# Two reordered mixer loops, feed-forward weights converted to bf16 in DRAM during the mixer, and the first feed-forward input taken through the mixer's x path

## The chip, the cores and the metric

The kernel runs on the 8 cores of one Trainium2 chip. Each core handles one half (4096 tokens) of one of four sequences; the cores do not talk to each other. The metric is the device time of the slowest core in microseconds (us), median of several runs. The engines of a core, in the names of the profile: PE (matrix products; PEld is its weight load), DVE (VectorE), ACT (ScalarE), POOL (GpSimd) and SP (SyncE, which here only issues DMAs). Each executes its own list in order; they meet at semaphores.

## What is computed

One transformer block with two mixers and a gated feed-forward:

```python
h = rmsnorm(x, norm_pre_mix);  proj = h @ w_in            # 1024 -> 4360
aq, ak, av, mq, mk, mv, mo, mi, mf, gates = split(proj)
attn_out = sliding_window_attention(rope(aq), rope(ak), av, sinks)   # window 128
mqk = silu(causal_depthwise_conv(cat(mq, mk), width 4))
cell = mlstm_chunkwise(mqk.., mv, mi, mf)                 # chunks of 128, running state C, n, m
mlstm_out = sigmoid(mo) * head_rmsnorm(cell)
merged = sigmoid(g_a) * (attn_out @ w_attn) + sigmoid(g_m) * (mlstm_out @ w_mlstm)
x = x + rmsnorm(merged @ w_out, norm_post_mix)
gate, up = split(rmsnorm(x, norm_pre_ffn) @ w_ffn_in)      # 1024 -> 2 x 2816
x = x + rmsnorm((silu(gate) * up) @ w_ffn_out, norm_post_ffn)
```

## The kernel before

The program has two blocks with a barrier between them. The **mixer block** works in steps of 256 tokens (two chunks of 128, numbered g; a step's number is s or t). Its **prefix half** (steps up to NP = 16) runs over the first 4096 tokens of the sequence only to build the mLSTM state (a core with the first half of a sequence does the same work on zeros). Its **main half** (s = 16 to 33) computes all outputs; in a step, PE works for chunk pair t (attention, cell), projects for u = t + 1, merges branches for v = t - 1 and does the output projection for w = t - 2. Each engine's order inside a step is written out by hand in `pe_mix`, `sp_mix`, `act_mix`, `dve_mix` and `pool_mix`. PSUM tiles are taken by PE in rotation from six banks (`take`), so a tile also waits until the one six places back has been read; two more banks are kept for `num` and `out`.

The path of x: SP loads a chunk into one of three buffers xb, ACT sums its squares (`square_x`, L729), POOL makes the inverse root (`rstd_x`, L1337), DVE scales (`head`, L979, tile h_sb), PE transposes (`turn_h`, L297) and ACT evicts to hT (L737). Then come the projections (`group`, L284): `proj_kvg` (keys, values, gate inputs; 8 columns of them in the prefix), `proj_tok` (MV, MO, q) and `proj_mqk`, which DVE convolves (`conv`, L1066 and L1068) and ACT and DVE activate (`tanh_c`, `silu`). The decay path: `log_f` (ACT), `cumsum` (PE), `alpha` (DVE), `turn_ab` (PE, L342), `running_max` (DVE, eight small operations, most dependent, L1032 to L1043), `decay` (ACT), `to_spread` (DVE), `spread` (PE), `log_w` (DVE), `exp_w` (ACT), `weigh_v` (POOL, L1352, tile Vp), `state_in` (PE, L365), `state` (DVE, L1089). In the main half `cell_scale` (POOL, L1412 to L1421) makes the factors of the head norm, `cell_out` (DVE) applies them, `turn_mo` and `turn_ao` (PE, L395) transpose; `scale_out` (DVE, L1168) and `residual` (POOL, L1446) finish chunk w; `rope_q` (DVE, L987) and `add_q` (POOL, L1364) prepare q for `turn_qk` (PE, L321). `scale_out` and `rope_q` share the tile rsq, so `rope_q` waits for `residual`.

The mixer's weights come as f32 through four stage buffers: 44 loads after the first ones are cast on POOL (`cast`, L1325 to L1329), three per step of the prefix.

The **feed-forward block** works in 8 tiles of 512 tokens: 22 pairs of gate and up groups (L1736, 8 matmuls each), then 8 groups of 22 for the output (L1779, f_Wfo), all taken by PE back to back. The input of a tile is loaded from out again (f_xh), normalised and transposed (L1744); for the first tile this happens at the start of the block. Its weights, 33 pieces, are DMAs issued by POOL that read f32 and write bf16 (L1688).

## Time and profile before

| | us |
|---|---|
| median of 3 runs (2459.2 to 2461.5) | 2461.3 |
| the profiled execution | 2485.9 |
| its span, slowest core (7) | 2484.3 |
| span of core 2 in it | 2453.8 |
| spans of all cores | 2448.5 to 2484.3 |

| stage on core 2 | from, to | length |
|---|---|---|
| start | 0 to 42.2 | 42.2 |
| prefix, steps 1 to 15 by hT's eviction | 42.2 to 353.2 | 311.0 |
| seam and first two main steps | 353.2 to 504.4 | 151.2 |
| main half, 12 steps | 504.4 to 1289.6 | 785.2 |
| last steps of the mixer | 1289.6 to 1452.1 | 162.5 |
| to the first feed-forward matmul | 1452.1 to 1493.1 | 41.0 |
| first feed-forward tile up to the last wait for weights | 1493.1 to 1600.4 | 107.3 |
| rest | 1600.4 to 2453.8 | 853.4 |

The rows below are those of one stage, engine or line at a time. Busy times of PE overlap (a matmul's record is longer than the distance to the next one), so its waits are the safer reading. Of a wait, the row names the engine and tile that ended it.

### The profile page before, as it was taken

The numbers are of one execution on the slowest core, as the hardware profiler recorded it, in microseconds if no ns is written. First come the engines' busy times: TensorE is split into PE (matmuls) and PEld (weight loads), VectorE is DVE, ScalarE is ACT, GpSimd is POOL, SyncE is SP. The second block draws the span as 40 slices with busy tenths as digits, with TensorE's granted clock in tenths as the row PEclk, the third lists the DMA queues.
The fourth block names the chain that finished last, engine by engine and source line by source line (L and its number), as shares of the span: only waits on it lengthen the run. The fifth ranks groups of instructions, "written<-read, shape, count | busy, mean of one in ns | idle before, by whom it ended". The sixth has DMA issues, their size and how long they took to land. (4 is left out here: it accounts for less than half of the span.)

```text
span 2484.3 us, 44986 instructions; the slowest of 8 cores (2448.5 to 2484.3 us)
## 1 busy us (share of the span) xinstructions
PE 2139.5 (86%) x13801; PEld 1215.2 (49%) x13801; DVE 994.7 (40%) x2391; ACT 842.2 (34%) x1907; POOL 999.4 (40%) x1502
## 2 busy tenths in 40 slices
PE   3666666888999899988889965889999999999998
PEld 2333343555666556665666642334444444444443
DVE  4445545655555655555565421212121222212121
ACT  3444444444444434444444312212121222222111
POOL 4766524566555555566665633220202020111102
PEclk9777787899789987899999987989999999999999
DMA  6444321111101111111111119931202020202101
GB/s 190 132 133 119 124 62 37 37 54 54 48 17 54 54 54 45 54 54 52 45 37 36 35 52 189 156 96 44 85 18 94 9 96 16 92 26 77 43 26 52
DMA packets 77544, 167.51 MB, mean 67 GB/s; under 512 B 8192, under 2 KB 36352, under 8 KB 77184
## 3 DMA queue, kind: packets, MB, share of 16 engines
q1 hardware_dynamic: 51440, 147.32, 18.4%
q0 software_dynamic: 25872, 17.30, 5.6%
q8 instruction: 120, 1.97, 0.3%
q14 instruction: 112, 0.92, 0.1%
HBM read 148.35 MB, written 33.55 MB: 73 GB/s over the span
## 5 line engine op out<-in xcount | busy, mean ns | idle before, releaser
L1736 PE MATMUL PS<-f_h2T,f_Wfi 128*128 128x512 bf16 x2816 | 615.9, 380 | 3.3 <-DMA f_Wfi<-w_fi 1.9
L1736 PEld LDWEIGHTS PS<-f_h2T,f_Wfi 128*128 128x128 bf16 x2816 | 274.5, 98 | 330.9 <-issue 7.5
L284 PE MATMUL PS<-hT,Wi 128*128 128x256 bf16 (+1 forms) x2816 | 374.8, 290 | 0.0
L284 PE MATMUL PS<-Wi,hT 128*128 128x512 bf16 (+2 forms) x1800 | 341.2, 336 | 35.6 <-ACT hT L737 34.9
L1779 PE MATMUL PS<-f_Wfo,f_actT 128*128 128x512 bf16 x1408 | 311.6, 383 | 18.6 <-DMA f_Wfo<-w_fo 18.6
L284 PEld LDWEIGHTS PS<-hT,Wi 128*128 128x128 bf16 x2816 | 286.7, 104 | 77.1 <-issue 18.5
L1850 DVE TENSOR_TENSOR f_actT<-f_sg,PS 128x512 bf16<-128x512 bf16 x176 | 120.8, 686 | 452.9 <-PE PS L1736 414.2
L284 PEld LDWEIGHTS PS<-Wi,hT 128*128 128x128 bf16 x1800 | 150.0, 104 | 179.1 <-issue 116.4
L1779 PEld LDWEIGHTS PS<-f_Wfo,f_actT 128*128 128x128 bf16 x1408 | 138.3, 98 | 190.6 <-issue 27.5
L1813 ACT ACTIVATE f_sg<-PS 128x512 bf16<-128x512 f32 x176 | 104.4, 597 | 364.9 <-PE PS L1736 364.9
L1861 DVE SCALAR_TENSOR_TENSOR f_r<-PS,f_yst,f_gains 128x512 f32<-128x512 f32 x64 | 45.1, 746 | 308.6 <-POOL f_yst L1701 308.6
L1693 POOL TENSOR_SCALAR f_hst<-f_hst 128x1 f32<-128x1 f32 x32 | 7.0, 217 | 374.6 <-ACT f_junk L1791 374.6
L1699 POOL TENSOR_TENSOR f_yst<-f_yst 128x1 f32<-128x1 f32 x32 | 6.2, 192 | 366.1 <-ACT f_junk L1828 366.1
L1068 DVE SCALAR_TENSOR_TENSOR cacc<-PS,convw_s,cacc 128x256 f32<-128x256 f32 x288 | 139.2, 483 | 32.3 <-DVE cacc L1068 0.9
L1431 POOL TENSOR_TENSOR mergedT<-prb 128x256 bf16<-128x256 f32 x128 | 100.7, 788 | 107.6 <-DVE prb L1156 107.5
L770 ACT ACTIVATE tg<-PS 128x512 bf16<-128x512 f32 x128 | 75.8, 592 | 193.2 <-PE PS L284 193.0
L1828 ACT ACTIVATE f_junk<-PS 128x512 bf16<-128x512 f32 x64 | 38.2, 597 | 300.2 <-PE PS L1779 300.2
L1352 POOL TENSOR_TENSOR Vp<-mvb,ew 128x516 bf16<-128x516 bf16 x64 | 67.1, 1048 | 173.4 <-ACT mvb L743 164.0
L284 PE MATMUL PS<-Wo,mergedT 128*128 128x512 bf16 x512 | 126.3, 404 | 10.4 <-DVE rsq L1168 6.9
L297 PE MATMUL PS<-idb_s,h_sb 128*128 128x128 bf16 x512 | 48.8, 252 | 99.5 <-DVE h_sb L979 99.5
L1156 DVE SCALAR_TENSOR_TENSOR prb<-tg,PS 128x512 f32<-128x512 bf16 x128 | 86.8, 679 | 37.9 <-PE PS L284 18.7
L297 PEld LDWEIGHTS PS<-idb_s,h_sb 128*128 128x128 bf16 x512 | 39.7, 116 | 110.4 <-issue 108.2
(169 smaller groups left out, 3088.8 us busy)
## 6 DMA issues: line engine op xcount, KB each, us to landing
xb<-xp SPq DMA_DIRECT2D x32, 512.0 KB, 5.4
xb<-xm SPq DMA_DIRECT2D x32, 512.0 KB, 5.2
xr<-xm SPq DMA_DIRECT2D x32, 512.0 KB, 5.6
out<-xr SPq DMA_DIRECT2D x32, 512.0 KB, 3.2
f_xh<-out SPq DMA_DIRECT2D x32, 512.0 KB, 6.3
f_xr<-out SPq DMA_DIRECT2D x32, 512.0 KB, 4.1
out<-f_xr SPq DMA_DIRECT2D x32, 512.0 KB, 2.8
f_Wfi<-w_fi POOLq DMA_DIRECT2D x22, 512.0 KB, 28.4
```

Source lines behind the costliest of these rows:

```text
L284: ins = e.matmul(out_ap, lhsT=l, rhs=r, start=(i == 0), stop=(i == n - 1))
L297: ins = e.transpose(B[:, k * 128:(k + 1) * 128], h_sb[g % 2][:, k * 128:(k + 1) * 128], idb[:])
L770: e.activation(out=tg[i % 2][:], in_=P[:, 0:2 * T1], func=AF.Tanh, scale=0.5).then_inc(f, 1)
L1068: ins = STT(out=y, in0=P[:, 1 + j:1 + j + T1], scalar=convw[:, m, j:j + 1], in1=y, op0=ALU.mult, op1=ALU.add)
L1156: STT(out=pr[i % 2], in0=tg[i % 2][:], scalar=1.0, in1=P[:, :], op0=ALU.add, op1=ALU.mult).then_inc(f, 1)
L1352: TT(out=Vp[g % 2][:, :, 0:129], in0=mvb[g % 2][:, :, 0:129], in1=bc(ew[t % 2][:, 0, c * 4:c * 4 + 4], 2, 129), op=ALU.mult).then_inc(vp_d ...
L1431: TT(out=mergedT[:, ob, :], in0=pr[i % 2][:, 0:T1], in1=pr[i % 2][:, T1:2 * T1], op=ALU.add).then_inc(mg_done, 1)
L1736: ins = e.matmul(RING[u % NR], lhsT=l, rhs=r, start=(i == 0), stop=(i == n - 1))
L1779: ins = e.matmul(RING[u % NR], lhsT=actT[:, jb, c * 128:(c + 1) * 128], rhs=Wfo[:, jb, nh * 512:(nh + 1) * 512], start=(jb == 0), stop=(jb ...
L1813: e.activation(out=sg[jb % 2][:], in_=RING[u % NR], func=AF.Silu).then_inc(rfree[u % NR], 1)
L1850: e.tensor_tensor(out=actT[:, jb, :], in0=sg[jb % 2][:], in1=RING[u % NR], op=ALU.mult).then_inc(rfree[u % NR], 1)
L1861: e.scalar_tensor_tensor(out=r2[nh], in0=RING[u % NR], scalar=yst[:, g % 8, 3:4], in1=gains2[:, 1, nh * 512:(nh + 1) * 512], op0=ALU.mult, ...
```

## The change

1. **Prefix order.** On all engines the parts of a step stand in another order; `cumsum`, `turn_ab`, `alpha`, `log_f` and `running_max` are now those of step t itself rather than of s + 1, at the step's end, and `state_in`/`state` of the second chunk go to the next step. `square_x` writes its unused output elsewhere and no longer waits for PE. Two weight loads are cast per step; the last eight of the 44 in the first main step.
2. **Main order.** All five lists are reordered.
3. **`cell_scale` split.** Two DVE operations (`cell_floor`) replace four small ones and an addition on POOL.
4. **Weights.** In main steps 17 to 27 POOL issues three DMAs per step that convert one piece each from f32 to bf16, DRAM to DRAM (w_bf). Mixer and feed-forward weights share one SBUF tensor, arena. SP loads the pieces with plain DMAs, six of them before the mixer's end, in a part of arena that w_out does not use.
5. **First feed-forward h.** Chunks 64 to 67 of the x path are the first four blocks of out, scaled by the gain, transposed and evicted in steps 31 and 32; the feed-forward reads them from hT.
6. **Start.** x is loaded ahead of the constants.

```diff
+    w_bf = nc.dram_tensor("w_bf", [NJB + NJB // 2, 128, 2048], BF16, kind="Internal").ap()
...
+        w_fi_v = w_fi.rearrange("(kc p) n -> p kc n", p=128)
+        w_fo_v = w_fo.rearrange("(jb p) n -> p jb n", p=128)
+        arena = es.enter_context(nc.sbuf_tensor("arena", [128, 8 * 2 * DFF + NJB * D], BF16))
+        hTr = es.enter_context(nc.sbuf_tensor("hT", [128, 3, 8, HL + T1], BF16))
+        hT = [hTr[:, i, :, :] for i in range(3)]
+        Wfi = arena[:, 0:8 * 2 * DFF].rearrange("p (k n) -> p k n", k=8)
+        Wfo = arena[:, 8 * 2 * DFF:8 * 2 * DFF + NJB * D].rearrange("p (k n) -> p k n", k=NJB)
+        wpieces = []
+        for q in range(NJB // 2):
+            for half in range(2):
+                c0 = half * DFF + q * 256
+                wpieces.append((Wfi[:, :, c0:c0 + 256], w_fi_v[:, :, c0:c0 + 256], 8))
+        for q in range(NJB // 2):
+            wpieces.append((Wfo[:, 2 * q:2 * q + 2, :], w_fo_v[:, 2 * q:2 * q + 2, :], 2))
+        NPC = len(wpieces)
+
+        def half_copy(i):
+            return w_bf[i].rearrange("p (a b) -> p a b", a=wpieces[i][2])
+
+        EARLY = 6
+        NX = 2 * NT
+
+        def load_w(e, i):
+            if i >= NW:
+                e.wait_ge(w2_in[i % NW], 16 * (i // NW))
+            e.dma_start(out=wpieces[i][0], in_=half_copy(i)).then_inc(w2_in[i % NW], 16)
+
+        def x_slot(g):
+            return g % 3 if g < NX + 2 else g - NX - 1
+
...
-                k = min(left, -(-NL // (NP + 2)))
+                k = min(left - 8, 2)
                 load_at[s] = (NL - left, NL - left + k)
                 left -= k
+            load_at[NP] = (NL - left, NL)
...
+                    if a:
+                        turn_h(2 * t)
                     if b:
                         turn_mk(2 * s)
+                    if a:
+                        turn_h(2 * t + 1)
+                    if s > 0:
+                        state_in(2 * s - 1)
...
+                    if s + 3 == NT:
+                        e.wait_ge(h_done, NX)
+                        e.dma_start(out=xb[0][:], in_=gains_d[:, 1, :]).then_inc(gf_in, 16)
+                    if s + 3 < NT + 2:
                         load_x(2 * s + 6)
...
+                    if s == NT + 1:
+                        e.wait_ge(wb_out, 16 * NPC)
+                        for ob in (6, 7):
+                            for kind in ("X", "Y"):
+                                b, u = at[kind, NT - 1, ob]
+                                e.wait_ge(full[b], u + 1)
+                        for i in range(EARLY):
+                            load_w(e, i)
...
+                def cell_floor(g):
+                    m = g - 2 * NP
+                    t, c = divmod(g, 2)
+                    r = nsc[:, m % 2, :]
+                    e.wait_ge(n_ssq, m + 1)
+                    e.wait_ge(e1_done, t - NP + 1)
+                    if m >= 2:
+                        e.wait_ge(t2_done, m - 1)
+                    after(TT(out=r, in0=nst[:, m % 2, 4:8], in1=e1q[t % 2][:, c * 4:c * 4 + 4], op=ALU.max))
+                    STT(out=r, in0=r, scalar=128.0 * EPS, in1=nst[:, m % 2, 0:4], op0=ALU.mult, op1=ALU.add).then_inc(c_var, 1)
...
+                    if nx:
+                        head(2 * nx)
+                    if a and not main:
+                        conv(t, 3)
+                    if a:
...
+                def convert(i):
+                    if i < NPC:
+                        e.dma_start(out=half_copy(i), in_=wpieces[i][1]).then_inc(wb_out, 16)
+
                 def cell_scale(g):
                     m = g - 2 * NP
                     t, c = divmod(g, 2)
                     r = nsc[:, m % 2, :]
-                    e.wait_ge(n_ssq, m + 1)
-                    e.wait_ge(e1_done, t - NP + 1)
-                    for h in range(4):
-                        ins = TS(out=r[:, h:h + 1], in0=nst[:, m % 2, 4 + h:5 + h], scalar1=e1q[t % 2][:, c * 4 + h:c * 4 + h + 1], scalar2=128.0 * EPS, op0=ALU.max, op1=ALU.mult)
-                    after(ins)
-                    after(TT(out=r, in0=r, in1=nst[:, m % 2, 0:4], op=ALU.add))
+                    e.wait_ge(c_var, m + 1)
...
+                    if s == NP:
+                        for j in range(load_at[s][0], load_at[s][0] + 4):
+                            cast(j)
                     if o:
                         rstd_o(2 * w + 1)
+                        residual(2 * w + 1)
+                    if s + 2 < NT + 2:
+                        rstd_x(2 * s + 4)
+                    if a:
+                        add_k(2 * u)
+                    if NP < s < NT:
+                        convert(3 * (t - NP - 1))
                     if b:
                         cell_scale(2 * t)
-                    if o:
-                        residual(2 * w + 1)
-                    if a:
-                        add_k(2 * u)
+                    if a:
...
+            def h2_part(ti, c):
+                if ti % 2:
+                    return h2T1[:, :, c * 128:(c + 1) * 128]
+                return hTr[:, 2 * (c // 2), :, HL + (c % 2) * 128:HL + (c % 2) * 128 + 128]
+
+            def h2_cols(ti, k):
+                if ti % 2:
+                    return h2T1[:, k, :]
+                return hTr[:, 0:3:2, k, HL:HL + T1]
...
+                            if ti == 0 and c:
+                                for i in range(W_AT[c - 1], W_AT[c]):
+                                    load_w(e, i)
```

The order in three places. The names read as before (L numbers are those of each kernel); arena stands for Wi, mqkT, h_sb, Vp, pT and others in the kernel after.

PE in the prefix, one step of before: transposes of h_sb (L297), MV (128x512), cumsum (L335), kvg (128x8), state_in (L365), turn_ab (L342), mqk (128x260).

```order
L297 MATMUL PS<-idb_s,h_sb 128x128 x8
L284 MATMUL PS<-Wi,hT 128x512 x8
L335 MATMUL PS<-lfp,trif_s 128x8
L297 MATMUL PS<-idb_s,h_sb 128x128 x8
L284 MATMUL PS<-Wi,hT 128x8 x16
L365 MATMUL PS<-Vp,ktm 64x129 x4
L342 MATMUL PS<-idf_s,ab 4x128 x4
L284 MATMUL PS<-Wi,hT 128x512 x8
L284 MATMUL PS<-hT,Wi 128x260 x8
L365 MATMUL PS<-Vp,ktm 64x129 x4
L284 MATMUL PS<-hT,Wi 128x260 x8
L348 MATMUL PS<-Rm,onesf_s 128x8
```

And after (L344 are the transposes of h, L402 turn_mk, L412 state_in, L382 cumsum, L389 turn_ab):

```order
L389 MATMUL PS<-idf_s,ab 4x128 x4
L344 MATMUL PS<-idb_s,arena 128x128 x8
L402 MATMUL PS<-idb_s,arena 128x128 x2
L344 MATMUL PS<-idb_s,arena 128x128 x8
L412 MATMUL PS<-arena,ktm 64x129 x4
L331 MATMUL PS<-arena,hT 128x8 x8
L402 MATMUL PS<-idb_s,arena 128x128 x2
L331 MATMUL PS<-arena,hT 128x8 x8
L331 MATMUL PS<-hT,arena 128x260 x8
L395 MATMUL PS<-Rm,onesf_s 128x8
L396 MATMUL PS<-Rm,sel_s 128x12
L331 MATMUL PS<-arena,hT 128x512 x8
```

The first row, turn_ab, closes the step before; cumsum is the row ahead of it. Both transposes now open the step, and MV stands behind the first mqk instead of between the transposes.

POOL in a main step, before: rstd_o's end, cell_scale (L1412 to L1421), residual, add_k, merge_add, rstd_x, add_q (L1364).

```order
L1439 TENSOR_TENSOR ost<-ost,nhalf 128x1
L1412 TENSOR_SCALAR nsc<-nst,e1q 128x1 x4
L1414 TENSOR_TENSOR nsc<-nsc,nst 128x4
L1415 TENSOR_TENSOR nsc<-nsc,nhalf 128x4
L1421 TENSOR_SCALAR T2g<-tmo,nsc 128x128 x4
L1446 TENSOR_TENSOR xr<-xr,rsq 128x512 x2
L1358 TENSOR_TENSOR qkr<-rsk 128x128 x2
L1431 TENSOR_TENSOR mergedT<-prb 128x256
L1337 TENSOR_SCALAR xrs<-xst 128x1
L1338 TENSOR_TENSOR xrs<-xrs,nhalf 128x1
L1364 TENSOR_TENSOR qkr<-rsq 128x2x4x64
```

After (L1554 residual, L1446 and L1447 rstd_x, L1467 add_k, L1516 a conversion, L1523 and L1529 what is left of cell_scale, L1473 add_q):

```order
L1547 TENSOR_TENSOR ost<-ost,nhalf 128x1
L1554 TENSOR_TENSOR xr<-xr,rsq 128x512 x2
L1446 TENSOR_SCALAR xrs<-xst 128x1
L1447 TENSOR_TENSOR xrs<-xrs,nhalf 128x1
L1467 TENSOR_TENSOR qkr<-rsk 128x128
L1516 DMA w_bf<-w_fi 1024x1x256
L1523 TENSOR_TENSOR nsc<-nsc,nhalf 128x4
L1529 TENSOR_SCALAR T2g<-tmo,nsc 128x128 x4
L1473 TENSOR_TENSOR qkr<-rsq 128x2x4x64
L1505 TENSOR_TENSOR arena<-Cst,fs 128x4x129
```

residual has moved ahead of cell_scale, add_q directly behind it, and conversions stand between.

SP at the seam of the blocks, before: the last stores and loads of the mixer, then the feed-forward.

```order
L652 DMA xr<-xm 128x1024 x2
L657 DMA out<-xr 128x1024 x2
L1551 UNCONDITIONAL_BRANCH
L1865 UNCONDITIONAL_BRANCH
L1643 DMA f_idb<-idb 128x128
L1644 DMA f_gains<-gains 128x2048
L1649 DMA f_xh<-out 128x1024 x4
L1654 DMA f_xr<-out 128x1024 x2
L1649 DMA f_xh<-out 128x1024 x4
```

After:

```order
L708 DMA xr<-xm 128x1024 x2
L163 DMA arena<-w_bf 128x8x256 x6
L713 DMA out<-xr 128x1024 x2
L1672 UNCONDITIONAL_BRANCH
L1956 UNCONDITIONAL_BRANCH
L1759 DMA f_idb<-idb 128x128
L1760 DMA f_gains<-gains 128x2048
L1770 DMA f_xr<-out 128x1024 x2
L1765 DMA f_xh<-out 128x1024 x2
L163 DMA arena<-w_bf 128x8x256 x12
L1765 DMA f_xh<-out 128x1024
L163 DMA arena<-w_bf 128x8x256 x4
```

The four loads of the first tile's h are gone, and weight pieces (L163) are issued here instead of on POOL, six of them before the last two stores.

## Rows read from the trace of the kernel before

**Rows 1.** Cores: span, mean granted clock of PE.

```profile
core 2: 2453.8 us, clock 0.931
core 7: 2484.3 us, clock 0.911
```

**Rows 2.** Windows, core 7, two main steps: length, busy by engine, clock, DMA.

```profile
638.20:710.30 72.10, 68.38 (x494) 43.96 (x493) 38.56 (x98) 28.98 (x76) 39.39 (x66) 0.80 0.14 46
...
1122.00:1187.40 65.40, 58.43 (x494) 39.90 (x493) 39.19 (x99) 28.98 (x77) 39.73 (x66) 0.97 0.15 51
```

**Rows 3.** Windows, core 2, by stage: PE, PEld, DVE, ACT, POOL busy, clock, DMA.

```profile
0.00:42.20 42.20, 7.29 (x58) 5.41 (x59) 15.91 (x48) 10.06 (x16) 7.50 (x23) 1.00 0.71 200
42.20:353.20 311.00, 194.05 (x1336) 115.76 (x1336) 157.35 (x495) 148.23 (x270) 196.05 (x183) 0.75 0.38 121
...
397.30:447.00 49.70, 34.13 (x269) 20.05 (x268) 29.41 (x87) 23.06 (x62) 26.87 (x48) 0.81 0.15 47
...
504.40:1289.60 785.20, 703.12 (x5906) 479.86 (x5904) 467.66 (x1166) 347.99 (x913) 478.44 (x781) 0.97 0.15 49
...
1600.40:2453.80 853.40, 844.38 (x4044) 388.12 (x4044) 178.56 (x242) 184.82 (x354) 127.45 (x208) 0.99 0.15 54
```

**Rows 4.** Waits of PE, core 2, 15 prefix steps: total us, times, longest.

```profile
PE PS L297 <- DVE h_sb L979: 66.1, 15, 5.2
PE PS L284 <- ACT hT L737: 30.7, 15, 2.2
PE PS L365 <- POOL Vp L1352: 19.6, 14, 1.7
```

**Rows 5.** Waits of PE, core 2, 12 main steps.

```profile
PE PS L321 <- POOL qkr L1364: 21.0, 12, 1.8
PE PS L395 <- DVE rsq L989: 17.9, 12, 1.8
PE PS L335 <- DVE prb L1156: 15.8, 12, 1.5
PE PS L417 <- DVE prb L1156: 11.3, 17, 0.9
PE PS L427 <- ACT hT L737: 7.2, 12, 0.7
PE PS L365 <- POOL Vp L1352: 5.0, 12, 0.4
```

**Rows 6.** Groups by line, DVE, core 2, prefix: busy, mean ns, idle before.

```profile
L1068 DVE SCALAR_TENSOR_TENSOR cacc<-PS,convw_s,cacc 128x256 f32<-128x256 f32 x90 | 43.5, 484 | 10.1 <-DVE cacc L1068 0.5 <-DVE cacc L1066 0.5
```

**Rows 7.** Groups by line, POOL, core 2, prefix: two kinds of casts.

```profile
L1325 POOL TENSOR_SCALAR Wi<-xr,gpre_s 128x512 bf16<-128x512 f32 x24 | 40.6, 1706 | 0.0
...
L1329 POOL TENSOR_SCALAR Wo<-xr 128x1024 bf16<-128x1024 f32 x4 | 11.5, 2881 | 0.0
```

**Rows 8.** Timeline, POOL, core 2, a main step: start, length.

```profile
1117.48 2.50 POOL L1446 TENSOR_TENSOR xr<-xr,rsq 128x512 f32<-128x512 f32 x2
```

**Rows 9.** Timeline, core 2, between the blocks.

```profile
1461.08 0.10 POOL L1675 MEMSET f_nhalf<- 128x1 f32 x1 [3.02 <-POOLq L1551]
...
1475.85 1.01 PE L1744 MATMUL PS<-f_idb,f_h 128*128 128x128 bf16 x8 [23.70 <-DVE f_h L1837]
...
1493.11 3.15 PE L1736 MATMUL PS<-f_h2T,f_Wfi 128*128 128x512 bf16 x7 [1.37 <-ACT f_h2T L1796]
```

**Rows 10.** First feed-forward tile, core 2: PE's wait, a window, POOL's DMA issues.

```profile
PE PS L1779 <- DMA f_Wfo<-w_fo: 18.1, 9, 3.0
...
1565.00:1600.40 35.40, 17.50 (x68) 6.14 (x66) 2.22 (x4) 2.80 (x4) 2.86 (x4) 0.68 1.01 156
...
1461.81 3.82 POOL L1688 DMA_DIRECT2D f_Wfi<-w_fi  x4 [0.64 <-POOL f_nhalf L1675]
...
1507.59 3.58 POOL L1688 DMA_DIRECT2D f_Wfi<-w_fi  x4
```

**Rows 11.** Timeline, SP, core 2: the first load of x.

```profile
8.60 0.43 SPq L618 DMA_DIRECT2D xb<-xp  x1
```

More of the change, by code:

```diff
@@ L163, in build_program @@
             xrs = sb("xrs", [128, 4], F32)
-            h_sb = [sb("h_sb%d" % i, [128, D], BF16) for i in range(2)]
-            hT = [sb("hT%d" % i, [128, 8, HL + T1], BF16) for i in range(3)]
             rsk = [sb("rsk%d" % i, [128, 2, 128], F32) for i in range(2)]
@@ L502, in pe_mix @@
                         proj_mqk(t, 2)
+                    if 0 <= s + 1:
+                        spread(s + 1)
+                    if main:
+                        turn_qk(2 * t)
                     if b:
-                        state_in(2 * s + 1)
+                        proj_tok("MV", 2 * s, C_MV)
                     if a:
                         proj_mqk(t, 3)
-                    if main:
+                    if b:
+                        proj_tok("MV", 2 * s + 1, C_MV)
+                        state_in(2 * s)
+                    if a:
+                        cumsum(t)
+                        turn_ab(t)
+                    if s == NP - 1:
+                        state_in(2 * s + 1)
+                    if t == NP - 1 or main:
                         turn_qk(2 * t + 1)
-                    if 0 <= s + 1:
-                        spread(s + 1)
                 for s in range(NP, NT + 2):
@@ L558, in pe_mix @@
                         turn_qk(2 * u)
+                    if c:
+                        branches(v, 2)
                     if b:
@@ L661, in sp_mix @@
                 load_x(1)
+                for dst, src in consts:
+                    e.dma_start(out=dst[:], in_=src).then_inc(const_in, 16)
                 for i in range(1, NSTG):
@@ new lines, in dve_mix @@
+                    if a:
+                        conv(t, 2)
+                    if s + 1 >= 0:
+                        log_w(s + 1)
+                    if nx:
+                        head(2 * nx)
+                    if a and not main:
+                        conv(t, 3)
+                    if a:
+                        alpha(t)
+                    if main:
+                        silu(t, 1)
+                        conv(t, 3)
+                    if nx:
+                        head(2 * nx + 1)
@@ L1243, in dve_mix @@
                         scale_out(2 * w + 1)
-                    if b:
-                        norm(2 * t)
                     if c:
                         merge(v, 0)
+                    if a:
+                        conv(u, 0)
+                    if b:
+                        cell_floor(2 * t)
+                    if s + 2 < NT + 2:
+                        head(2 * s + 4)
+                    if a:
+                        rope_q(2 * u)
+                        silu(u, 0)
+                    if c:
+                        merge(v, 1)
                     if b:
@@ L1465, in pool_mix @@
                     nx = s + 3 if s + 3 <= NP else (NP + 1 if s == NP - 1 else None)
+                    j0, j1 = load_at[s]
+                    if main:
+                        add_k(2 * t)
+                        add_q(2 * t)
+                        add_k(2 * t + 1)
+                    if nx:
+                        rstd_x(2 * nx)
+                    if j0 < j1:
+                        cast(j0)
                     if b:
@@ L1477, in pool_mix @@
                         weigh_v(2 * s + 1)
-                    if main:
-                        add_q(2 * t)
-                    if nx:
-                        rstd_x(2 * nx + 1)
+                    for j in range(j0 + 1, j1):
+                        cast(j)
                     if main:
                         add_q(2 * t + 1)
-                    for j in range(*load_at[s]):
-                        cast(j)
                 floor_w(NP)
@@ L1709, in tail @@
                                         in1=r2[nh], op=ALU.add).then_inc(y_new, 1)
-                pn = 4
-                for i in range(pn):
-                    load_w(i)
-                for c in range(NS):
-                    head(c)
                 for ti in range(NT2):
```

496 lines of the change are left out of this document (238 added, 258 removed).

## The prediction

> **How the page is read.** The medians come first, then the spans of the cores. The median of the runs is 2461.3 us; the profiled execution took 2485.9 us, of which 2484.3 is the span of core 7. Core 2 needed 2453.8 in the same execution [rows 1]. The 30 us between them are no other work: where core 7 was granted 0.80 of the clock a step took 72.1 us, where it was granted 0.97 it took 65.4 [rows 2]. So I read waits and make the sum on core 2, and subtract it from the profiled 2485.9 and then, unchanged, from the median (24.6 less): I assume that the 0.8 stretches come as often after the change as before.
>
> **What bounds the kernel now.** The table of stages [rows 3] shows four different regimes. In the prefix half (15 steps in 311.0 us, 20.7 each) no engine is near full: PE 62% by a busy time that overlaps, VectorE 51%, ScalarE 48%, GpSimd 63%, clock 0.75. Nothing is saturated, so a chain through the in-order engines sets the period. In the main half (12 steps in 785.2, 65.4 each) PE is busy 90% at 0.97. In the feed-forward after its first tile (853.4 us) PE is at 99% and clock 0.99: only fewer or shorter matmuls would help there, and the change brings neither. Between lies a hole. The waits of PE tell which chain: in the prefix it waited 66.1 us for h_sb, 30.7 for hT's eviction, 19.6 for Vp, 116.4 in all, 7.8 a step [rows 4]; in the main half the six rows sum to 78.2 us, 6.5 a step [rows 5].
>
> **Prefix half.** Before, both `head` calls stand last on VectorE, behind two convolutions and two silus, and PE's next step begins with `turn_h`, which needs them; that is the 4.4 us a step of h_sb. PE then did `MV` and `cumsum` ahead of the second `turn_h`. After, one head stands ahead of the last convolution and one right behind `alpha`, both `turn_h` open the step, and everything that waits on GpSimd (`MV`, `state_in`) comes last; `state_in(2s+1)` has moved into the next step. `cumsum` and `turn_ab` close the step, so that `running_max` runs while PE transposes. Walking the new order round by the rows: PE's part that is not a wait is 20.7 - 7.8 = 12.9 us. Of the three waits h_sb goes (both heads are done when PE gets there), about 1 us of hT stays, since the second `kvg` still needs an eviction that starts at the end of `turn_h`, and some 0.2 of Vp; I add 0.9 for the new places where PE can stand (`cumsum` behind the log on ScalarE, `turn_ab` behind `alpha`, which is now behind the last convolution). That is 15.0, 5.7 less. The floor is VectorE: 157.35/15 = 10.5 us busy, 0.7 a step of idle inside the convolutions [rows 6], and about as much inside `running_max`, so 12 and with hand-overs 13.2: the best case is 7.5 a step. GpSimd has two weight loads a step to cast where it had three (2 x 1.706 us for one of w_in [rows 7]), 3.4 less out of 13.1 busy, and isn't in the way. The other bound is a gain of 2.7 a step: PE's 12.9 us were measured at a mean clock of 0.75 [rows 3], and grow by some 3 us if the denser step is granted less. Taken: 15 x 5.7 = 86, bounds 40 and 112.
>
> **The seam.** The reordering helps the last two prefix steps too, by my estimate 5 us together. The first main step, 49.7 us now, pays: the eight pieces of w_out are left for it, 2.88 us each to cast [rows 7], 23 us more on GpSimd, which was busy 26.9 of 49.7 [rows 3]; that just fills it, and four of them stand ahead of `cell_scale`. I put it at 3 longer. Net 2 saved, bounds -8 and 8.
>
> **Main half.** The largest waits are one chain: GpSimd does `cell_scale`, then `residual` of the step before last (2.50 us for the pair [rows 8]), only then may `rope_q` reuse rsq, and only then `add_q` runs; PE waits 21.0/12 = 1.75 us a step for that product at `turn_qk` and 1.5 for rope's PSUM bank [rows 5]. The change puts `residual` ahead of `cell_scale`, `rope_q` ahead of `cell_out`, and replaces the four small GpSimd operations of `cell_scale` by two on VectorE. `cumsum` (15.8 us in the row, 1.3 a step) now stands behind `scores_T`; `scores` (11.3) behind the next `turn_h` and `MV`. Walking the new order with six PSUM banks in rotation, I find PE held at: `scores(2t+1)` until the second convolution frees its bank, 0.6; `scores_T(2t+1)` until `causal`, 0.4; `spread` behind `norm`, 0.5; `turn_mo`, 0.4. That is 1.9 in the place of 6.5, and 0.8 of the lower clock that followed the long waits comes back: 5.4 a step. Thirteen full steps give 70; the step ahead of them 4, the first one past them 3. Sum 77; bounds 2 a step (28) and 8 a step (110). Three conversion DMAs a step cost GpSimd 0.95 us each to issue (3.82 for four [rows 10]), hidden as long as GpSimd is not the bound: it is busy 478.4/12 = 39.9 of 65.4 [rows 3], and becomes 40.4 of 60.
>
> **The hole between the halves.** The first feed-forward instruction on GpSimd starts at 1461.08, the first feed-forward matmul at 1493.11; in between PE waits 23.70 us at a stretch for the loads of f_xh and what follows them [rows 9]. After, these four blocks are normalised and transposed in the last main steps and the first six weight pieces land under the last `proj_out`, so the first matmul can start just behind the barrier: 32.0 saved, bounds 22 and 33. What is late next is the weights.
>
> **First tile.** PE waited 18.1 us nine times for f_Wfo, while the clock was 0.68 in that stretch [rows 10], some 4 us more. Before, each 0.5 MB piece was read as 1 MB of f32 and cast on its way. After, 27 pieces, 14.2 MB, are left at the barrier; at the 200 GB/s of the first 42 us [rows 3] that is 71 us, with 3 MB of blocks ahead of them 86, and they are needed over some 80. They go as plain copies, so I take the waits as gone: 22 saved, bounds 8 and 23. The first 20 or so matmuls run at 1.2 GHz as before.
>
> **Start.** x is loaded ahead of the constants (8.60 us before [rows 11]), but the weights and constants still have to land: 3 saved, bounds 0 and 6.
>
> **Sum.** 86 + 2 + 77 + 32 + 22 + 3 = 222. The profiled execution would take 2485.9 - 222 = 2264, the median 2461.3 - 222 = 2239.
>
> **Rivals.** (a) The waits change names. An in-order engine with a new order gets new stalls that reading does not show; half of the gain in both loops, 43 and 38 in place of 86 and 77, and 40 in place of 54 at the hole: 222 - 96 = 126 saved, 2335. For it: every engine is in order and 60% busy, so each early item holds the next. Against it: the walk above found none of over 1 us. (b) All waits go: prefix 112, main 110, the rest 64: 2175. Against it: VectorE's floor and the 8 casts. (c) The clock. On core 7 a step at 0.80 took 6.7 us more than one at 0.97 [rows 2]; were the denser main half granted 0.8 throughout, its 16 steps would lose 16 x 6.7 = 107 and the median be 2346. Against it: the feed-forward keeps PE at 99% for 853 us at 0.99. The Trainium skill (TensorE: Matmul & The Clock Gate, the note on the peak-current limiter in Part 1) says that a third core with dense matmuls brings the whole die to 13/16 of the clock for as long as the load lasts; by it this rival would be the rule, and the 0.99 of the feed-forward, with eight cores at work, disagrees with it. (d) Slower. If GpSimd does not issue a conversion in 0.95 us but is held while it builds and places 1024 rows in DRAM, the main half is bound by it: it has 60 - 40.4 + 2.9 = 22 us of room a step, 7.5 for each of three issues. To eat the whole gain of 222 in eleven steps takes 20 us a step more, some 14 us an issue; at 20 us an issue it is (60 - 22) x 11 = 418 slower than forecast, 2657. The four issues of 3.82 us speak against it. (e) That the conversion or the early load doesn't take place: not open, as the code has them.
>
> The Trainium skill (DMA: Bandwidth & Descriptors, the section SWDGE vs HWDGE vs iDMA) says that descriptors of GpSimd's DMAs are written into SBUF by GpSimd itself, and that VectorE can lock it out there in its two-port mode. By that rule rival (d) would have a cause, but four issues beside a busy VectorE in the feed-forward took 3.58 us, the idle ones 3.82 [rows 10].
>
> **Chances.** The forecast (2195 to 2290) 0.63; (a) 0.19; (b) 0.07; (c) 0.07; (d) 0.04. The likeliest is 2239. The range reaches below the forecast by a part of (b) and up to (a), which leaves out some 2 in 10: 2185 to 2335. 0.2% either way is what a measurement can tell from no change; no case but (d) comes near it or beyond, so faster 0.95, same 0.01, slower 0.04.
>
> **What would show it.** Evictions of hT on ScalarE 15.0 apart in the prefix and 60 in the main half; h_sb no longer first among PE's waits in the prefix; `turn_qk` gone from its list in the main half; the first feed-forward matmul within 1 us of the first feed-forward instruction; no wait for f_Wfo. It is wrong if a prefix step stays above 18 us, if a conversion's issue takes over 3 us on GpSimd, or if the main half shows a clock of 0.8 on most cores.

## The result, and the profile after

The kernel after takes 2184.6 us (2183.4 to 2184.8) where the kernel before took 2461.3: 0.8877 of it, 95% interval 0.8857 to 0.8897, 277 us less. The forecast was 2239, 222 less, with a range from 2185 up. The profiled execution took 2183.4 us, its cores 2174.5 to 2181.9. In a fourth execution one whole die ran at a clock of 0.81 to 0.82 and it took 2528.4 us; such executions are left out of every number here.

The core lines, as in [rows 1], and core 7's window of one main step, as in [rows 2]:

```profile
core 2: 2174.5 us, clock 0.976
...
core 7: 2181.9 us, clock 0.972
```

```profile
514.00:571.10 57.10, 56.47 (x501) 38.98 (x496) 37.84 (x102) 29.01 (x78) 39.98 (x60) 1.00 0.42 86
```

On every core the clock is 1.00 in the main half and 0.99 or more in the feed-forward; the stretches at 0.80 did not come. So the profiled executions differ by more (302.5 us) than the medians (277); core 2, which had no such stretch before either, gives 2453.8 - 2174.5 = 279.3, and the comparison is made on it. The windows of core 2 after, with the columns of [rows 3]: the start, 15 prefix steps, the first main step, 12 main steps, the whole feed-forward.

```profile
0.00:39.40 39.40, 9.75 (x66) 6.54 (x66) 13.93 (x47) 10.24 (x16) 6.23 (x20) 0.87 0.80 219
39.40:246.00 206.60, 156.71 (x1315) 100.89 (x1329) 154.41 (x496) 144.90 (x268) 165.15 (x174) 0.91 0.51 156
280.20:336.50 56.30, 32.22 (x265) 19.61 (x268) 31.64 (x91) 21.87 (x61) 48.47 (x46) 0.82 0.31 98
392.30:1075.90 683.60, 670.66 (x5821) 467.61 (x5904) 454.04 (x1212) 344.16 (x914) 468.29 (x690) 1.00 0.38 82
1238.50:2174.50 936.00, 924.01 (x4388) 423.44 (x4448) 198.51 (x268) 207.46 (x389) 130.18 (x216) 0.99 0.21 69
```

| stage, core 2 | before | after | saved | forecast |
|---|---|---|---|---|
| start | 42.2 | 39.4 | 2.8 | 3 |
| prefix, 15 steps | 311.0 | 206.6 | 104.4 | 86 |
| seam and first two main steps | 151.2 | 146.3 | 4.9 | 2 + 4 |
| main half, 12 steps | 785.2 | 683.6 | 101.6 | 12 x 5.4 = 65 |
| last steps, to the last mixer matmul | 162.5 | 153.3 | 9.2 | 5 + 3 |
| from there to the first feed-forward matmul | 41.0 | 9.3 | 31.7 | 32 |
| feed-forward | 960.7 | 936.0 | 24.7 | 22 |

Five terms came within 3 us. The two loops gave 55 us more than forecast, nearly the whole miss of 57 on this core (279.3 against 222). A prefix step takes 13.8 us (forecast 15.0), a main step 57.0 (60.0). PE's waits in the prefix, which answer to [rows 4]:

```profile
PE PS L331 <- ACT hT L818: 12.6, 28, 1.2
PE PS L389 <- DVE ab L1113: 11.9, 15, 3.3
PE PS L395 <- DVE Rm L1138: 10.1, 12, 1.2
PE PS L412 <- POOL arena L1461: 8.0, 8, 1.8
PE PS L344 <- DVE arena L1066: 3.3, 1, 3.3
PE PS L412 <- DVE Cst L1176: 1.4, 8, 0.2
```

h_sb (arena, L1066) is left once; with two small rows all waits are 48.5 us, where three rows had 116.4. For the main half, [rows 5] leave out a seventh wait of the kernel before, the first row here; the other three are those of the kernel after:

```profile
PE PS L388 <- DVE rsq L1168: 3.6, 13, 0.3
...
PE PS L466 <- DVE cacc L1155: 4.0, 12, 0.4
PE PS L444 <- DVE mo_out L1243: 3.3, 12, 0.5
PE PS L331 <- DVE rsq L1268: 0.5, 2, 0.2
```

That is 7.8 us in place of 81.8, and `turn_qk` waits for nothing. So in both loops the saving is larger than the waits that went: 104.4 against 67.9, and 101.6 against 74.0. The rest, some 36 and 28 us, is time in which PE works. The windows show it too: PE's busy time for the same work fell from 194.1 to 156.7 and from 703.1 to 670.7 (some 5 us of the second fall are 85 matmuls that the record of core 2 lacks; core 0, with 5908, has 675.4), and the clock rose from 0.75 to 0.91 and from 0.97 to 1.00. The first feed-forward matmuls and the issue of a conversion on GpSimd:

```profile
1238.47 23.74 PE L1835 MATMUL PS<-hT,arena 128*128 128x512 bf16 x96 [9.29 <-PEq L1672]
...
L1516 POOL DMA_DIRECT2D w_bf<-w_fi x22: 853/868/1039, 349.7 to 755.0; - x22
```

After the barrier's 9.29 us PE runs without a wait for weights ([rows 9, 10]); an issue takes 0.87 us in the middle (forecast 0.95).

### The profile page after: what moved, and what is told of

It is laid out like the page before. It is cut to its first block and busy times, and to the rows that moved or that the text cites. A ratio compares the mean times of both kernels' runs of the same rounds, so it can differ in the third digit from the quotient of the medians.

```text
span 2181.9 us, 45069 instructions; the slowest of 8 cores (2174.5 to 2181.9 us)
## 1 busy us (share of the span) xinstructions
PE 2027.0 (93%) x13801; PEld 1167.7 (54%) x13801; DVE 982.5 (45%) x2455; ACT 832.9 (38%) x1906; POOL 962.3 (44%) x1342
## 5 line engine op out<-in xcount | busy, mean ns | idle before, releaser
L331 PE MATMUL PS<-hT,arena 128*128 128x256 bf16 (+1 forms) x2816 | 348.3, 275 | 0.5 <-DVE arena L1054 0.5
L331 PE MATMUL PS<-arena,hT 128*128 128x512 bf16 (+2 forms) x1800 | 309.0, 314 | 15.2 <-ACT hT L818 13.2
L1835 PE MATMUL PS<-hT,arena 128*128 128x512 bf16 x1408 | 309.9, 380 | 9.4 <-PEq L1672 9.4
L1835 PE MATMUL PS<-f_h2T,arena 128*128 128x512 bf16 x1408 | 306.5, 379 | 0.0
L1877 PE MATMUL PS<-arena,f_actT 128*128 128x512 bf16 x1408 | 305.2, 379 | 0.0
L331 PEld LDWEIGHTS PS<-hT,arena 128*128 128x128 bf16 x2816 | 274.3, 99 | 54.5 <-issue 6.6
L1835 PEld LDWEIGHTS PS<-hT,arena 128*128 128x128 bf16 x1408 | 134.8, 96 | 176.9 <-issue 13.4
L1877 PEld LDWEIGHTS PS<-arena,f_actT 128*128 128x128 bf16 x1408 | 137.8, 98 | 166.1
L1835 PEld LDWEIGHTS PS<-f_h2T,arena 128*128 128x128 bf16 x1408 | 137.3, 98 | 163.3
L331 PEld LDWEIGHTS PS<-arena,hT 128*128 128x128 bf16 x1800 | 146.0, 101 | 130.4 <-issue 39.3
L331 PE MATMUL PS<-arena 128*128 128x256 bf16 x1024 | 132.7, 273 | 0.0
L331 PE MATMUL PS<-arena,mergedT 128*128 128x512 bf16 x512 | 119.0, 387 | 10.6 <-DVE rsq L1268 7.3
```

The lines of the kernel that those rows point to most:

```text
L331: ins = e.matmul(out_ap, lhsT=l, rhs=r, start=(i == 0), stop=(i == n - 1))
L1835: ins = e.matmul(RING[u % NR], lhsT=l, rhs=r, start=(i == 0), stop=(i == n - 1))
L1877: ins = e.matmul(RING[u % NR], lhsT=actT[:, jb, c * 128:(c + 1) * 128], rhs=Wfo[:, jb, nh * 512:(nh + 1) * 512], start=(jb == 0), stop=(jb ...
```

## The experiments

Times are medians. Most runs change one thing in the kernel after or in the kernel before, and in all but one two theories were set against each other ahead of it. A step is the distance of hT's evictions on ScalarE, and windows and waits are those of core 2. PE's part beside the waits is the length of a window less all of PE's waits in it.

| kernel | us | of the kernel before (95%) | what changed |
|---|---|---|---|
| after | 2184.6 | 0.888 (0.886 to 0.890) | |
| heads_last | 2259.6 | 0.918 (0.916 to 0.919) | after, heads last |
| resid_last | 2261.7 | 0.919 (0.918 to 0.921) | after, residual behind cell_scale |
| cell_pool | 2219.2 | 0.900 (0.898 to 0.902) | after, cell_floor on GpSimd |
| cum_early | 2183.1 | 0.883 (0.872 to 0.893) | after, cumsum ahead of scores_T |
| hold_q | 2266.6 | 0.922 (0.920 to 0.924) | after, GpSimd held 5 us a step |
| hold_fill | 2250.8 | 0.917 (0.913 to 0.921) | hold_q and 12 idle matmuls a step |
| convert2 | 2220.4 | 0.903 (0.902 to 0.905) | after, conversions twice |
| early0 | 2197.9 | 0.894 (0.892 to 0.896) | after, no early weights |
| before_heads | 2457.1 | 0.998 (0.998 to 0.999) | before, heads earlier |
| before_resid | 2437.3 | 0.990 (0.989 to 0.992) | before, residual first |
| before_fill | 2450.3 | 0.996 (0.995 to 0.998) | before, 12 idle matmuls a prefix step |
| act_cast | 2180.8 | 0.887 (0.885 to 0.888) | after, 8 casts on ScalarE |
| cast_fill2 | 2168.9 | 0.883 (0.882 to 0.884) | 8 casts on ScalarE and idle matmuls |

**The heads, undone in after and done alone in before.**

```diff
-                    if nx:
-                        head(2 * nx)
                     if a and not main:
                         conv(t, 3)
...
-                    if nx:
-                        head(2 * nx + 1)
                     if a:
                         silu(t, 2)
...
                         running_max(t)
+                    if nx:
+                        head(2 * nx)
+                        head(2 * nx + 1)
```

> The kernel after, with one thing undone: in the prefix both head calls stand last on VectorE again. Theory A (the place of the heads carries the prefix gain, by the wait and by the clock that falls with it): a prefix step goes from 13.8 us to 16.5 to 18, PE waits for h of the next step some 3 us a step, the mean granted clock of the prefix falls from 0.91 to below 0.85, and the total grows by 40 to 60 us, to about 2235. Theory B (the other moves, cumsum and turn_ab at the step's end and both transposes first, carry it): under 10 us more, 2185 to 2195.

> The kernel before with the two head calls of the prefix moved ahead alone, one ahead of the last convolution and one behind it. Undone in the kernel after, this cost 4.6 us a prefix step. Theory A (the place of the heads is worth that by itself): 45 to 70 us less, mean clock of the prefix above 0.85. Theory B (the rest of the old order, running_max early and cumsum between the transposes, gives part of it back as waits for other tiles): 10 to 40 us less.

Undone, a prefix step takes 18.3 us and the total grows by 75, more than theory A said: the clock falls to 0.74, and PE waits for h again. Done alone, it gives 4 us, less than either theory. First the window of heads_last's 15 prefix steps and PE's waits in it, then the waits of before_heads:

```profile
42.60:317.80 275.20, 193.28 (x1333) 123.95 (x1334) 156.82 (x494) 141.63 (x267) 154.56 (x170) 0.74 0.33 116
...
PE PS L344 <- DVE arena L1066: 62.6, 16, 4.4
PE PS L389 <- DVE ab L1113: 11.5, 15, 2.7
PE PS L331 <- ACT hT L818: 7.8, 16, 0.9
```

```profile
PE PS L335 <- ACT lfp L786: 53.5, 16, 3.9
PE PS L284 <- ACT hT L737: 31.6, 17, 2.2
PE PS L365 <- POOL Vp L1354: 21.7, 16, 1.7
PE PS L297 <- DVE h_sb L979: 10.5, 15, 2.2
```

In heads_last the 15 steps are 68.6 us longer than in the kernel after, but the waits grew only from 48.5 to 81.9. The other 35 us are PE's part beside the waits, for the same matmuls: 12.9 us a step, as in the kernel before, where the kernel after has 10.5.

In before_heads the wait for h_sb falls from 66.1 to 10.5 us and comes back a little later: `cumsum`, between the two transposes, waits 53.5 us for the logarithm. So the parts of the new prefix order don't add up: the heads alone are worth 4 us, all the rest without them 36 (311.0 against 275.2), both together 104. That `cumsum` at the step's end is the part of the rest that counts is read from this wait; it was not run alone. This is rival (a) of the prediction, at work in half of the change.

**residual ahead of cell_scale, the same both ways.**

```diff
                         rstd_o(2 * w + 1)
-                        residual(2 * w + 1)
...
                         cell_scale(2 * t)
+                    if o:
+                        residual(2 * w + 1)
```

> The kernel after, with one thing undone: in the main half GpSimd does cell_scale and only then residual of chunk 2w+1, as before. Theory A (the chain that the prediction named as the largest wait): PE waits 1 to 1.7 us a step for qkr again, 16 steps, 15 to 27 us more in all, 2200 to 2212. Theory B (slack elsewhere in the new order covers it): under 4 us more.

> The kernel before with one row order of the change alone: residual of chunk 2w+1 ahead of cell_scale on GpSimd in the main half. Undone in the kernel after, the same order cost 5.8 us a step. Theory A (the parts add up): 4 us a step or more are gained here too, 60 us or more in all. Theory B (the order matters so much there only because rope_q stands ahead of cell_out on VectorE in the kernel after; here the gain is at most the 1.75 us that PE waits for qkr, part of it taken up by the next wait): 5 to 20 us less, 2441 to 2456.

Undone, a main step takes 62.8 us in place of 57.0, and the total grows by 77, three times theory A; done alone in before, 63.7 in place of 65.4 and 24 us in all, a little over theory B. The reason for the difference is in VectorE's timeline of resid_last, a step from 894.6 us, `rope_q` and then `cell_out`:

```profile
922.38 0.69 DVE L1074 TENSOR_TENSOR rsq<-PS,csb 128x512 f32<-128x512 f32 x1 [5.39 <-POOL xr L1554]
...
924.58 0.75 DVE L1243 TENSOR_TENSOR mo_out<-T2g,PS 128x256 bf16<-128x256 bf16 x2
```

PE then waits for mo_out and not for qkr as I had expected; its wait and the window, 12 steps of resid_last:

```profile
PE PS L444 <- DVE mo_out L1243: 56.5, 12, 5.0
...
393.00:1146.90 753.90, 696.49 (x5905) 481.88 (x5904) 448.42 (x1212) 344.25 (x914) 466.79 (x690) 0.96 0.32 74
```

After the change `rope_q` stands ahead of `cell_out`, and it waits for `residual`; with `residual` behind `cell_scale` all of VectorE's list stands 5.39 us. The order of one engine is the condition for that of another.

**cell_floor on GpSimd, cumsum's place.** cell_pool puts the four small operations and the addition of `cell_scale` back on GpSimd and drops `cell_floor`; cum_early moves one line of PE's list.

```diff
                         turn_mk(2 * t + 1)
+                    if a:
+                        cumsum(u)
+                    if b:
                         scores_T(2 * t + 1)
-                    if a:
-                        cumsum(u)
```

> The kernel after, with one thing undone: cell_floor is gone from VectorE and its work is four small operations and an addition on GpSimd again, ahead of the root in cell_scale. Theory A (it shortens a chain on which PE stands, to mo_out): 0.5 to 1 us a half step on 32 chunks, 10 to 25 us more, waits for mo_out longer. Theory B (it only frees GpSimd, which is no bound): under 4 us either way.

> The kernel after with cumsum of the main half ahead of scores_T(2t+1) again, as before. Theory A (there it takes a PSUM bank out of turn, and PE waits 1.3 us for merge to free it, as before): 0.5 to 1.3 us a step, 8 to 20 us more. Theory B (the place counts only together with the rest of the old order, or six banks in rotation are free early enough now): within 3 us.

cell_pool is some 35 us slower (theory A, and above its bounds): a main step takes 58.7 us, and the wait for mo_out is 24.7 us in 12 steps where it was 3.3, at a clock still of 1.00. cum_early changes nothing (2183.1; theory B): in the new order `cumsum` does not wait for a bank in its old place either, where it waited 1.3 us a step before [rows 5].

**What a wait costs beside its length.** hold_q adds work on GpSimd ahead of `add_q` (the first three lines), hold_fill has that and adds PE work in the wait that follows from it.

```diff
+                    if a and b:
+                        for i in range(4):
+                            after(TT(out=scr[:, 0:4], in0=scr[:, 4:8], in1=scr[:, 4:8], op=ALU.pow))
                     if a:
                         add_q(2 * u)
...
                     P, B, f = take(("qkT", g))
+                    if g > 2 * NP and g % 2 == 0:
+                        for i in range(12):
+                            e.matmul(P[:, 0:512], lhsT=idb[:], rhs=Wi[:, i % 8, C_MV:C_MV + 512], start=True, stop=True)
```

> The kernel after with GpSimd held for some 5 us (four powers of 128x4, 1.04 us each and their gaps) ahead of the first add_q of each main step. Theory A (a wait costs more than its length): PE's waits grow, and the step grows by more than they do, since the granted clock falls below the 1.00 it has now, by 0.2 us or more for each us of wait; 30 to 90 us more in all. Theory B (a wait costs its length): the step grows by what the waits grow. Under 10 us more if GpSimd's 4.6 us of waiting for nsc take it up.

> The kernel hold_q with 12 matmuls of 128x512 more in each main step, written into the bank that turn_qk takes and overwrites, just where PE waits 4.3 us for qkr. They are 2.6 us of work at full clock and change no dependency. Theory A (some 2.2 us of the 5.9 by which hold_q lengthened the step are the lower clock behind the wait): the step is 60.5 to 61.5 us in place of 62.9, the clock 0.99 or more in place of 0.96, the total 20 to 35 us below that of hold_q. Theory B (the wait counts by its length alone): the step stays at 62.9 or more.

The windows of 12 main steps, and PE's wait, first hold_q:

```profile
399.40:1154.20 754.80, 693.86 (x5822) 479.38 (x5905) 454.33 (x1212) 345.53 (x914) 517.73 (x738) 0.96 0.32 74
...
PE PS L369 <- POOL qkr L1474: 51.5, 12, 4.3
```

and hold_fill:

```profile
404.40:1142.40 738.00, 701.54 (x5953) 480.63 (x6048) 454.30 (x1212) 345.46 (x913) 516.63 (x738) 1.00 0.34 76
...
PE PS L372 <- POOL qkr L1477: 20.4, 12, 1.7
```

Against the kernel after, hold_q's 12 steps are 71.2 us longer, while all of PE's waits grew by 48.0 (55.8 against 7.8); in all it is 82 us slower, theory A. The other 23.2 us go with the clock, 0.96 for 1.00, and PE's busy time, 23 us more for the same matmuls. Where they are lost is seen in a single step of hold_q:

```profile
745.15 0.59 PE L369 MATMUL PS<-idb_s,qkr 128*128 128x128 bf16 x4 [4.30 <-POOL qkr L1474]
...
745.64 1.91 PE L332 MATMUL PS<-arena 128*128 128x256 bf16 x8
...
748.23 1.05 PE L332 MATMUL PS<-arena 128*128 128x256 bf16 x8
```

Right behind the wait eight matmuls take 1.91 us, at the lower of the two levels, 1.2 GHz; 2.6 us later eight of the same form take 1.05, at 2.4.

hold_fill gives PE 144 matmuls more in these steps and is 16.8 us shorter, at 1.00; the total is 16 less, under theory A's bounds. Its waits are 30.6 us in all, so PE's part beside them is 707.4 where hold_q has 699.0. By the 80 matmuls of 128x512 that take 17.43 us in the feed-forward, 144 are some 31 us of work (an estimate); they cost 8.4, so some 23 came back, as much as the clock had cost.

resid_last gives the same price without any added work: its 12 steps are 70.3 us longer for 49.2 us more of waits, at 0.96. So a wait of 4 to 5 us in each step costs nearly half as much again, by the clock behind it. In cell_pool waits of up to 2.4 us left the clock at 1.00 and cost only their length: 20.9 us for 20.3 more of waits. The Trainium skill (TensorE: Matmul & The Clock Gate, HAM oscillation — how this bites in real kernels) describes a loop that waits for data in each round and starts each at the lower clock; the step of hold_q above agrees.

before_fill tests the same in the kernel before, with 12 such matmuls just ahead of `turn_h` in each of 15 prefix steps.

```diff
+                    if 0 < s:
+                        for i in range(12):
+                            e.matmul(PS[6][:, 0:512], lhsT=idb[:], rhs=Wi[:, i % 8, C_MV:C_MV + 512], start=True, stop=True)
                     if a:
                         turn_h(2 * t)
```

> The kernel before, with 12 extra matmuls of 128x512 in each of 15 prefix steps, written to an unused PSUM bank just where PE waits for h_sb. They add work and change no dependency; 12 take 2.6 us at full clock and 5.1 at half, and the wait there is 4.4. Theory A (a wait costs more than its length, since the granted clock falls behind it; 57 us of the prefix were lost to that): the prefix gets shorter by 15 to 45 us although PE does more, mean clock above 0.85 from 0.75. Theory B (the chain through the other engines alone sets the period): no gain, 0 to 40 us more.

```profile
44.40:343.50 299.10, 209.67 (x1506) 119.92 (x1507) 157.75 (x495) 147.36 (x269) 193.95 (x183) 0.86 0.42 126
```

The clock rises from 0.75 to 0.86, and the prefix is 11.9 us shorter with 180 matmuls more; the total 10. The sign is theory A's, the size below it: the clock is a part of the price, and the waits themselves, of which 89 us are left, are the other.

**Conversions and early weights.** convert2 issues each conversion a second time, into a tensor that nothing reads; early0 sets EARLY to 0.

```diff
                         e.dma_start(out=half_copy(i), in_=wpieces[i][1]).then_inc(wb_out, 16)
+                        e.dma_start(out=w_b2[i].rearrange("p (a b) -> p a b", a=wpieces[i][2]), in_=wpieces[i][1]).then_inc(wb_out, 16)
...
-        EARLY = 6
+        EARLY = 0
```

> The kernel after with each conversion issued twice, the second into another DRAM tensor: six issues and some 9 MB more of DRAM traffic a step instead of three. Theory A (the conversions lie beside other work, as the prediction has it): 33 more issues of 0.7 us on GpSimd, which is busy 39 of 57 us a step, and 0 to 10 us more in all. Rival (d) of the prediction (GpSimd or the DMA queues are bound by them): over 5 us a step more, 55 us or more in all.

> The kernel after with no weight piece loaded before the barrier: the first 18 follow the loads of f_xr and the first f_xh in the feed-forward block. Theory A (the early pieces are what lets the first feed-forward matmul start at once): it starts 5 to 9 us later, and the total is 4 to 12 us longer. Theory B (the barrier and the start of PE's queue take 9.3 us and hide it): under 3 us.

Doubled, conversions cost 36 us, between the two theories. Most steps grow by 1.1 us, but two by 19 and 11, where GpSimd stands ahead of an issue, 15.1 and 8.4 us, and waits for nothing that the trace shows:

```profile
484.14 0.85 POOL L1517 DMA_DIRECT2D w_bf<-w_fi  x1
500.12 0.85 POOL L1518 DMA_DIRECT2D w_b<-w_fi  x1 [15.13 <-issue]
```

So at six issues a step GpSimd can be held, as rival (d) has it, though what holds it stays open. At three it was not: the steps of the kernel after with conversions and the ones behind them both take 57.0. In early0 PE waits 21.4 us for the first piece in place of the barrier's 9.3, 12.1 more, and the total grows by 13, just above theory A; the six pieces loaded ahead of the barrier are worth that.

**The first main step, and a faster version.** The eight casts of w_out moved to ScalarE:

```diff
+                def cast_a(j):
+                    dst, src, k0, g, w, name = later[j]
+                    i = NF + j
+                    e.wait_ge(w_cp, j)
+                    e.wait_ge(stg_in[i % NSTG], 16 * (i // NSTG + 1))
+                    e.activation(out=dst[:, k0, :], in_=stage(i, g, w)[:, 0, :], func=AF.Copy).then_inc(w_cp, 1)
```

> The kernel after with the last eight weight casts, those of w_out in the first main step, on ScalarE instead of GpSimd. That step takes 56.3 us, and PE waits 10.7 and 7.1 us at a stretch for mo_out, which is made behind cell_scale, behind four casts of 2.9 us on GpSimd; ScalarE is busy 21.9 us of the 56.3. Theory A (the casts hold cell_scale): the step takes 40 to 46 us, the total 10 to 16 us less, 2169 to 2175. Theory B (the loads of the last pieces or the decay chain set the step): under 3 us less.

> As act_cast, the eight casts of w_out on ScalarE, but put where it is idle: four behind the first tanh of the convolutions, where it stands still for 9.3 us, and four at the step's end. In act_cast they stood ahead of square_n and tanh_o and so held the same cell_scale from the other side. Theory A (casts ahead of a late input of cell_scale hold the first main step, on whichever engine): the waits of 10.7 and 7.1 us for mo_out fall below 5 together, the step takes 43 to 48 us in place of 56.3, the total is 8 to 13 us less, 2172 to 2177. Theory B (the chain of the first step is as long without casts): under 3 us less.

act_cast is 4 us faster (2 against the kernel after when that ran again), within the intervals: the total is theory B's, but not for its reason. GpSimd was free, yet PE still waited 10.6 us at a stretch for mo_out. VectorE's first operation of `cell_floor` waited 6.00 us for ScalarE's `square_n`, since the second four casts stood ahead of it:

```profile
308.40 0.16 DVE L1245 TENSOR_TENSOR nsc<-nst,e1q 128x4 f32<-128x4 f32 x1 [6.00 <-ACT nst L901]
```

With them in ScalarE's idle place (act_cast2) one execution took 2175.8 us, as theory A had it. The longest wait for mo_out is 5.9 us and the step takes 52.7 in place of 56.3, less of a gain than theory A's 43 to 48. The same kernel again (cast_act) missed its 2174 to 2178: cast_act and its partner with idle matmuls (cast_fill) had medians of 2202.4 and 2193.5, with stretches at a lower clock on some cores. On the cores of the profiled executions without one, cast_act took 2169.5 to 2174.3 us and cast_fill 2160.8 to 2166.1. `fill(n)` issues n matmuls of 128x512; beside the places in the diff there are three ahead of `state_in` and three ahead of `turn_ab`, and for the first two pairs of mo_out PE's wait for the `num` bank moves behind them.

```diff
+                    if 0 < s:
+                        fill(4)
                     if 0 <= s + 1:
                         spread(s + 1)
...
                     P, B, f = take((kind, g))
+                    if kind == "moT" and g < 2 * NP + 2:
+                        fill(12 if g == 2 * NP else 8, P)
```

> The kernel act_cast2 once more, for an interval and as the partner of cast_fill: 2174 to 2178, some 9 us below the kernel after (one undisturbed execution took 2175.8), of which 7.6 us are the first two main steps (52.7 and 52.0 in place of 56.3 and 55.8).

> The kernel cast_act with extra matmuls of 128x512 at places where PE waits anyway: in each prefix step 4 ahead of spread, 3 ahead of state_in and 3 ahead of turn_ab, and 12 and 8 ahead of the two transposes of mo_out in the first main step. Theory A (the 2.3 us by which every fourth prefix step is longer are the lower clock behind waits): all prefix steps take 13.1 to 13.3 us, the clock of the prefix is above 0.97, the total is 8 to 14 us below cast_act. Theory B (the period is set elsewhere, and the extra 2.1 us a step stand on PE's own path): steps of 14 us or more, 0 to 20 us slower.

> The kernel cast_fill once more, beside the kernel after. Theory A (the lower clock behind PE's waits costs the prefix some 8 us, the casts on GpSimd some 8): 2166 to 2171, 14 to 18 us below after_same. Theory B (what is saved there comes back as waits later): 2178 or more.

cast_fill2 is cast_fill run beside the kernel after again (2182.4 there): 2168.9, 13.5 us less, theory A but for half a microsecond. Prefix steps of 15.3 us, every third or fourth in the kernel after, are gone, and all but a few take 13.0 to 13.2:

```profile
42.20:243.00 200.80, 175.63 (x1459) 107.48 (x1459) 154.81 (x495) 144.72 (x267) 165.75 (x174) 0.96 0.52 159
```

## Why the prediction was right, and where it was wrong

The time came out 0.4 us below the stated range, since the two terms of the loops were too small.

**What bounds it, hole, first tile, start.** Right in size by the table, and the first tile has no wait for weights left. The first matmul does start right behind the barrier, which itself is 9.3 us. early0 tests the loads ahead of the barrier; no run undoes the conversion, the new path of the first h or the new start, so these terms rest on the windows alone.

**The seam.** Its total is right partly by luck, since its parts missed both ways: the first main step paid 6.6 us for its casts where I had put 3, the two prefix steps ahead gave 9.9 for 5, and the second main step 1.6 for 4.

**Prefix half: the term was mis-sized, by the step "PE's part that is not a wait is 20.7 - 7.8 = 12.9 us".** I kept that part as it was, and allowed only that it might grow at a lower clock. Measured it is (206.6 - 48.5)/15 = 10.5, 36 us less in 15 steps. The waits fell less than I said, to 3.2 a step and not to 2.1 (17 us the other way): behind ab and Rm PE stands 1.5 us a step, where I had added 0.9 for new places, and behind Vp 0.5 where I had 0.2. 86 + 36 - 17 is the 104.4 measured, within rounding. heads_last shows that the part comes and goes with the waits and the clock: at 0.74 it is 12.9 us a step again, for the same matmuls. before_fill and cast_fill2 show the direction from the other side.

**Main half: three terms were mis-sized.** "1.9 in the place of 6.5": measured 0.65, since of the four new waits that I walked to, the one at scores (cacc, 0.3 a step) and the one at `turn_mo` (0.3) are there, and those for `causal` and `norm` are not: 1.25 a step. The 6.5 itself lacked the seventh row, 0.3 a step. "0.8 of the lower clock comes back": PE's part beside the waits fell from 58.6 to 56.3, by 2.3 a step, 1.5 more than I said. Together 8.5 in place of 5.4, above my bound of 8. hold_q, hold_fill and resid_last show the price from the other side.

**From profile to median.** I took the 24.6 us between profiled execution and median as unchanged. The stretches at 0.80 did not come in the executions of after (2183.4 profiled, 2184.6 in the middle), so this step fails for the profiled time by 26 us; the median was not touched by it.

**The rivals.** (b) gave the nearest time, 2175, but not by its reason: 3.2 us of waits a prefix step are left, and the clock made up for them; that it came so near is luck. (a) did not happen in the whole change, and did in before_heads. (c) fell: the denser main half ran at 1.00 on all eight cores, so the rule of the Trainium skill (TensorE: Matmul & The Clock Gate, Part 1) that dense work on three cores brings a die to 13/16 does not hold for this execution. (d) did not come at three issues a step, and at six it cost 36 us in all. The row that was to speak against it is weaker than it was read: beside the four issues of 3.58 us VectorE was busy for only some 1.0. In the kernel after it was busy 66% of the main half (454.0 of 683.6 us), and the issues still took 0.69 and 0.87 us in the middle. GpSimd's 40.4 us a step is 40.0 if the addition that leaves `cell_scale` is counted too; nothing hangs on it.

## What to carry to other kernels

Where PE waits for a few microseconds in every round of a loop, price the wait above its length: read PE's busy time for the same matmuls at both clocks, and count what comes back when the wait goes; idle matmuls put into the wait test that in one run. Here waits of 4 to 5 us cost nearly half as much again, and waits of up to 2.4 us their length only. Price a reordering as a whole, by walking all lists: here the same row was worth 24 us alone and 77 in its company, another 4 and 75. Before moving work from a busy engine to an idle one, look at what stands behind it in the new list.

## What the runs showed that was not expected

More matmuls made a kernel faster three times, without any work taken away (before_fill 10 us, hold_fill 16, cast_fill some 8 by the cores compared). GpSimd issued 33 converting DMAs of 0.5 MB each in 0.69 to 0.87 us in the middle, and with 66 of them stood still for 15.13 us between two.
